# Attention run between the convolution's products, modulation moved to the merging stage, and a nine-step prefix pipeline

### What does this kernel compute?

```python
def gla_recurrence(q, k, v, la, S0):
    ...
    def step(S, inp):
        qb, kb, vb, lb = inp
        bcum = jnp.cumsum(lb, axis=1)
        ...
        o = (jnp.einsum('bhij,bjhv->bihv', scores, vb)
             + jnp.einsum('bihd,bhdv->bihv', qb * jnp.exp(bcum), S))
        blast = bcum[:, -1]
        S = (jnp.exp(blast)[..., None] * S
             + jnp.einsum('bjhd,bjhv->bhdv', kb * jnp.exp(blast[:, None] - bcum), vb))
        return S, o
...
def token_mixer(h, S0, conv_prev, ...):
    z = h @ w_in
    q, k, v, g, a, cb, cc, ch, ga, gb = jnp.split(z, ...)
    ...
    S_new, o = gla_recurrence(q, k, v, la, S0)
    o = o * lax.rsqrt(jnp.mean(o * o, axis=-1, keepdims=True) + EPS) * gla_norm_g
    o = o.reshape(Bn, L, GLA_VAL) * jax.nn.silu(g)
    y_a = o @ w_gla_out
    conv, new_buf = causal_conv(cc * ch, conv_prev, conv_w, conv_b)
    y_b = (cb * conv) @ w_conv_out
    merged = jax.nn.sigmoid(ga) * y_a + jax.nn.sigmoid(gb) * y_b
    return merged @ w_o, S_new, new_buf

def layer(x, c, S0, conv_prev, p):
    mod = (c @ w_mod + b_mod)[:, None, :]
    sh1, sc1, g1, sh2, sc2, g2 = jnp.split(mod, N_MOD, axis=-1)
    h = rmsnorm(x, norm1_g) * (1 + sc1) + sh1
    m, S_new, buf = token_mixer(h, S0, conv_prev, ...)
    x = x + g1 * m
    h = rmsnorm(x, norm2_g) * (1 + sc2) + sh2
    gt, upv = jnp.split(h @ w_ffn_in, 2, axis=-1)
    x = x + g2 * ((jax.nn.silu(gt) * upv) @ w_ffn_out)
    return x, S_new, buf
```

### Which lines change?

Three parts. (1) The GLA tile is cut into finer steps (A scores, V values, S state product, O output, U state update, N norm statistics, F gating, C transposes) that span four tiles, and they are run between the half-steps of the convolution by `spread`; GLA and convolution share PSUM banks 2, 3, 6 and 7 for their products, banks 0, 1 and 4, 5 being kept for O and for A/S. Scratch buffers move so that the convolution's output no longer overlies them, the convolution keeps two ring rows in place of its full input, and its taps are computed before the third product. (2) The late modulation runs in the merging stage: one y group, then one modulation step, and the residual gains are computed on 3 rows and spread over partitions by a selector product. (3) The prefix and the norms become nine steps, in each of which the transposes and gates of the next block, the state of the last one, the keys of this one and the row norms of the one after the next are stepped in turn.

```diff
+        xnP, r_xnP = ring("xnP", B0, 2048, 16, "pre")
...
+        Sbfs = view(C0 + 17408, 4096).rearrange("p (s h v) -> p s h v", s=2, h=NH)
+        r_Sbfs = [mreg("Sbfs%d" % s, [(C0 + 17408 + s * 2048, C0 + 17408 + (s + 1) * 2048)], "gla") for s in range(2)]
+        s0s, r_s0s = ring("s0s", C0 + 21504, 4096, 2, "gla", F32)
+        Xs = view(C0 + 29696, 4096, F32)
+        r_X = mreg("X", [(C0 + 29696, C0 + 33792)], "gla")
+        sTm, r_sTm = ring("sTm", D0 + 40960, 1024, 2, "gla")
+        kdtm, r_kdtm = ring("kdtm", D0 + 43008, 1024, 2, "gla")
+        ogb, r_ogb = ring("ogb", U0, 2048, 2, "gla")
+        vtm, r_vtm = ring("vtm", U0 + 4096, 2048, 2, "gla")
+        ojunk = view(U0 + 14336, 2048)
...
+        ubr, r_ubr = ring("ubr", U0 + 8192, 2056, 2, "conv", F32)
+        NU4 = 2 + GRP[4][1] - 64 + 34 * 2
+        ub4 = view(U0 + 12304, NU4 * 4, F32)
+        r_ub4 = mreg("ub4", [(U0 + 12304, U0 + 12304 + NU4 * 4)], "conv")
...
+        def merge(gens):
+
+            lists = [g for g in gens if g is not None]
+            while lists:
+                for g in list(lists):
+                    try:
+                        next(g)
+                    except StopIteration:
+                        lists.remove(g)
+
+        def spread(gens):
+
+            todo = [[g, n, 0] for g, n in gens]
+            while todo:
+                e = min(todo, key=lambda x: (x[2] + 0.5) / x[1])
+                try:
+                    next(e[0])
+                    e[2] += 1
+                except StopIteration:
+                    todo.remove(e)
...
         def mod_tm_gen():
...
+            cp(sel[0:3, 0, :], identf[0:3, 0:1].broadcast_to([3, 128]), [r_identf], [r_sel])
+            cp(sel[0:3, 1, 0:32], identf[0:3, 1:2].broadcast_to([3, 32]), [r_identf], [r_sel])
+            cp(sel[0:3, 1, 32:64], identf[0:3, 2:3].broadcast_to([3, 32]), [r_identf], [r_sel])
             for six, gB, r_gB, bo in ((2, gB1, r_gB1, 0), (5, gB2, r_gB2, D)):
+                dma("sp", grow[0:3, 1, :], bcp_d[0:3, bo:bo + D], [], [r_grow[1]])
+                for k in range(KT):
+                    u = wrow(w_mod[k * 128:(k + 1) * 128, six * D:(six + 1) * D])
+                    for hf in range(2):
+                        mm(psf(6 + hf)[0:3, :], cTb[:, k, :], u.row(hf * 512, 512), k == 0, k == KT - 1, [r_cTb, u.reg], [r_ps[6 + hf]])
+                    yield
+                for hf in range(2):
+                    tt(grow[0:3, 0, hf * 512:(hf + 1) * 512], psf(6 + hf)[0:3, :], grow[0:3, 1, hf * 512:(hf + 1) * 512], ALU.add, [r_ps[6 + hf], r_grow[1]], [r_grow[0]])
+                yield
                 for ty in range(2):
+                    for hf in range(2):
+                        b = 6 + hf
+                        mm(psf(b)[0:R, :], sel[0:3, ty, 0:R], grow[0:3, 0, hf * 512:(hf + 1) * 512], True, True, [r_sel, r_grow[0]], [r_ps[b]])
+                        act(gB[0:R, ty, hf * 512:(hf + 1) * 512], psf(b)[0:R, :], AF.Copy, [r_ps[b]], [r_gB[ty]])
+                    yield
...
+        def norm_a(i):
+            tiles = blk_tiles(i)
...
+                xo = rot("xnP", 16)
...
-        def pre_front(pb, wk):
+        def pre_gate(pb):
...
+        def mbank():
+            return [2, 3, 6, 7][rot("mbank", 4)]
...
-        def gla_V(t, wv):
+        def gla_V(t, wv, hf):
...
-        def gla_B(t):
...
+        def gla_S(t, s):
+            R = tile_cols(t)[1]
+            vi, si = gst[t]["vi"], gst[t]["si"]
+            p0, p1 = (0, R) if s is None else (32 * s, 32 * s + 32)
+            for h in range(NH):
+                mm(psf(4 + h // 2)[:, (h % 2) * 256:(h % 2 + 1) * 256], kdtm[si][p0:p1, h * 128:(h + 1) * 128], vtm[vi][p0:p1, h * 256:(h + 1) * 256], True, True,
+                   [r_kdtm[si], r_vtm[vi]], [r_ps[4 + h // 2]])
...
+        def gla_O(t):
             c0, R = tile_cols(t)
             vi, si = gst[t]["vi"], gst[t]["si"]
+            gst[t]["ob"] = [0, 1]
+            for h in range(NH):
+                bo = gst[t]["ob"][h // 2]
...
+        def gla_U(t):
+
+            for h in range(NH):
+                pv = psf(4 + h // 2)[:, (h % 2) * 256:(h % 2 + 1) * 256]
+                if t == 0:
+                    tt(S32[:, h, :], S32[:, h, :], pv, ALU.add, [r_S32[h], r_ps[4 + h // 2]], [r_S32[h]])
                 else:
+                    stt(S32[:, h, :], S32[:, h, :], eb[:, h, t - 1:t], pv, ALU.mult, ALU.add, [r_S32[h], r_eb[h], r_ps[4 + h // 2]], [r_S32[h]])
...
+        def gla_N(t):
+
+            R = tile_cols(t)[1]
...
+            gst[t]["so"] = so
+            for h in range(NH):
+                if t < NPT - 1:
+                    act(Sbf[:, h, :], S32[:, h, :], AF.Copy, [r_S32[h], r_eb[h]], [r_Sbf[h]], scale=eb[:, h, t:t + 1])
+                bo = gst[t]["ob"][h // 2]
+                act(ojunk[0:R, h * 256:(h + 1) * 256], psf(bo)[0:R, (h % 2) * 256:(h % 2 + 1) * 256], AF.Square, [r_ps[bo]],
+                    [r_ojunk[h], r_ssqo[so]], accum_out=ssqo[0:R, so, h:h + 1])
+                if h == 1:
+                    yield
...
+            yield
+
+        def gla_F(t):
+            R = tile_cols(t)[1]
+            so, oi = gst[t]["so"], rot("og", 2)
+            gst[t]["og"] = oi
+            for h in range(NH):
+                bo = gst[t]["ob"][h // 2]
+                stt(ogb[oi][0:R, h * 256:(h + 1) * 256], psf(bo)[0:R, (h % 2) * 256:(h % 2 + 1) * 256], rstdo[0:R, so, h:h + 1],
+                    gsg[t][0:R, h * 256:(h + 1) * 256], ALU.mult, ALU.mult, [r_ps[bo], r_rstdo[so], r_gsg[t]], [r_ogb[oi]])
...
         def gla_gen(wv):
             order = [16] + list(range(NPT))
             n = len(order)
+
+            def at(i):
+                return order[i] if 0 <= i < n else None
+
+            for step in range(n + 3):
+                a, b, c, d = at(step), at(step - 1), at(step - 2), at(step - 3)
+                if a is not None:
+                    gla_A(a)
+                if c is not None:
+                    gla_F(c)
+                yield
+                if a is not None:
+                    gla_V(a, wv, 0)
+                    yield
+                    gla_V(a, wv, 1)
+                    yield
+                if b is not None:
+                    if b == NPT:
+                        gla_O(b)
+                        for s in range(2):
+                            gla_S(b, s)
+                            gla_X(s)
+                    else:
+                        gla_S(b, None)
+                        gla_O(b)
+                        gla_U(b)
+                    if d is not None:
+                        gla_C(d)
+                    yield
+                    yield from gla_N(b)
+                elif d is not None:
+                    gla_C(d)
+                    yield
+            for h in range(NH):
+                act(S32[:, h, :], S32[:, h, :], AF.Copy, [r_S32[h], r_eb[h]], [r_S32[h]], scale=eb[:, h, NPT - 1:NPT])
+
+
+        def conv_gen(bank):
...
+                def taps(g):
+                    c0, n = GRP[g]
+                    ci = rot("tmpB", NT4)
+                    cx, r_cx = tmpB[:, ci, :], r_tmpB[ci]
+                    npr = n if g < 4 else n4
+                    U, ru = (ubr[g % 2], [r_ubr[g % 2], r_vecs]) if g < 4 else (ub4, [r_ub4, r_vecs])
+                    act(cx[:, 0:npr], U[:, 0:npr], AF.Identity, ru, [r_cx], scale=w[0], bias=bb)
+                    stt(cx[:, 0:npr], U[:, 1:1 + npr], w[1], cx[:, 0:npr], ALU.mult, ALU.add, ru + [r_cx], [r_cx])
+                    stt(cx[:, 0:npr], U[:, 2:2 + npr], w[2], cx[:, 0:npr], ALU.mult, ALU.add, ru + [r_cx], [r_cx])
...
-                    yield
-                cv(4)
+                    cx, r_cx = taps(g)
+                    yield
+                    cv(g, cx, r_cx)
+                    if g == 3:
+                        cx, r_cx = taps(4)
+                    yield
+                cv(4, cx, r_cx)
                 yield
 
...
+        run(norm_a(1))
+        run(norm_t(0))
+        run(pre_gate(0))
+        NBK = NPB + NG
+        for s_ in range(NBK):
+
+            ga_ = [norm_t(s_ + 1)] if s_ + 1 < NBK else []
+            if s_ + 1 < NPB:
+                ga_.append(pre_gate(s_ + 1))
+            merge([chain(*ga_),
+                   pre_state(s_ - 1) if 0 <= s_ - 1 < NPB else None,
+                   pre_keys(s_, wk) if s_ < NPB else None,
+                   norm_a(s_ + 2) if s_ + 2 < NBK else None])
...
-        interleave(gla_gen(wv), chain(mod_fm_gen([(2, 3, 2), (3, 4, 3)]), mod_tm_gen()))
+        conv = conv_gen(mbank)
+        gla = gla_gen(wv)
+        spread([(gla, 114), (conv, 80)])
...
-        run(conv_gen())
...
-        run(y_gen())
+
+        def ybank():
+            return rot("ybank", 6)
+
+        merge([y_gen(ybank), chain(mod_tm_gen(), mod_fm_gen([(2, 3, 2), (3, 4, 3)], ybank))])
```

More of the change, by code:

```diff
@@ L297, in ring @@
             return vs, rs
-        xnP, r_xnP = ring("xnP", B0, 2048, 8, "pre")
-        xnP2, r_xnP2 = ring("xnQ", D0 + 24576, 2048, 4, "pre")
```

(140 more changed lines are left out.)

113 lines of the change are left out of this document (37 added, 76 removed).

### What did one profiled run look like?

One profiled execution on the slowest core, in us unless ns is written; L12 is line 12 of the kernel. 1 busy time (PEld: TensorE's weight loads), 2 busy tenths in 40 slices (PEclk: granted clock), 3 DMA queues, 4 the chain that ended last, 5 costly groups with the idle time before them and its releaser, 6 DMA issues.

```text
span 1569.4 us, 22700 instructions; the slowest of 8 cores (1561.1 to 1569.4 us)
## 1 busy us (share of the span) xinstructions
PE 1352.2 (86%) x7580; PEld 713.7 (45%) x7676; DVE 722.5 (46%) x1261; ACT 520.5 (33%) x1131; POOL 109.7 (7%) x208
## 2 busy tenths in 40 slices
PE   0477669996664775999999999999999999999997
PEld 0333334543341343555555555555555544555543
DVE  1456547642453464666643333397222354222387
ACT  2545557432441343232321111188111100111233
POOL 2100000001001001000000000101000001000000
PEclk9988769998776987999999999999999999999999
DMA  9931120206424204222121221363222203421122
GB/s 203 171 108 54 55 87 15 34 8 88 94 41 59 43 1 81 41 41 35 29 47 28 37 45 28 61 215 55 41 41 39 30 1 47 68 41 31 38 121 101
DMA packets 43233, 94.21 MB, mean 60 GB/s; under 512 B 5264, under 2 KB 8224, under 8 KB 43120
## 3 DMA queue, kind: packets, MB, share of 16 engines
q0 software_dynamic: 29264, 53.02, 22.3%
q1 hardware_dynamic: 13856, 39.74, 7.7%
HBM read 135.49 MB, written 10.25 MB: 93 GB/s over the span
## 4 chain that ended last, share of the span: by engine, by line
PE 72%; ACT 10%; DVE 7%; issue 6%; DMA 5%; POOL 0%; ACTq 0%; DVEq 0%; POOLq 0%; SPq 0%
PE psum L460 69%; ACT sb_arena L443 7%; DVE sb_arena L446 3%; DMA sb_wring<-wfm 3%; PE psum L463 2%; DVE sb_arena L454 2%; ACT sb_tmpB L443 1%; DMA sb_arena<-xp 1%; DMA sb_wring<-w_mod 1%; DMA sb_wring<-w_in 1%; DVE sb_arena L457 1%; ACT sb_rstd L443 1%; DVE sb_arena L450 1%; ACT sb_rstdo L443 1%; ACTq L170 0%
## 5 line engine op out<-in xcount | busy, mean ns | idle before, releaser
L460 PE MATMUL psum<-sb_arena,sb_wring 128*128 128x384 bf16 (+3 forms) x4405 | 801.9, 342 | 4.6 <-DVE sb_arena L446 2.0
L460 PEld LDWEIGHTS psum<-sb_arena,sb_wring 128*128 128x128 bf16 x4448 | 431.6, 97 | 368.1 <-issue 8.3
L460 PE MATMUL psum<-sb_wring,sb_arena 128*128 128x512 bf16 (+2 forms) x1615 | 374.8, 387 | 44.3 <-DVE sb_arena L457 16.0
L443 ACT ACTIVATE sb_tmpB<-psum 128x384 f32<-128x384 f32 (+1 forms) x264 | 140.2, 532 | 595.4 <-PE psum L460 556.5
L460 PEld LDWEIGHTS psum<-sb_wring,sb_arena 128*128 128x128 bf16 (+1 forms) x1660 | 163.0, 101 | 243.9 <-issue 73.3
L446 DVE TENSOR_TENSOR sb_arena<-psum,sb_tmpB 128x384 bf16<-128x384 f32 (+4 forms) x214 | 123.8, 586 | 282.2 <-PE psum L460 265.7
L446 DVE TENSOR_TENSOR sb_arena<-psum,sb_arena 128x512 f32<-128x512 f32 (+6 forms) x164 | 120.5, 736 | 80.2 <-PE psum L460 73.0
L433 POOL DMA_DIRECT2D sb_wring<-wfm x140 | 75.4, 541 | 799.8 <-PE psum L460 760.9
L463 PE MATMUL psum<-sb_identb,sb_arena 128*128 128x128 bf16 (+2 forms) x636 | 64.7, 256 | 68.3 <-DVE sb_arena L450 26.4
L446 DVE TENSOR_TENSOR sb_tmpB<-psum,sb_tmpB 128x384 f32<-128x384 f32 (+2 forms) x80 | 47.7, 598 | 148.4 <-PE psum L460 146.5
L460 PE MATMUL psum<-sb_arena 128*128 128x256 bf16 (+4 forms) x400 | 83.3, 361 | 24.9 <-DVE sb_arena L454 20.6
(11 more groups left out here) (88 smaller groups left out, 533.8 us busy)
## 6 DMA issues: line engine op xcount, KB each, us to landing
sb_wring<-wfm POOLq DMA_DIRECT2D x140, 256.0 KB, 4.9
sb_arena<-xm SPq DMA_DIRECT2D x32, 512.0 KB, 7.8
sb_arena<-xp SPq DMA_DIRECT2D x16, 512.0 KB, 11.1
ym<-sb_arena SPq DMA_DIRECT2D x16, 512.0 KB, 2.6
sb_wring<-w_ffn_out POOLq DMA_DIRECT2D x22, 256.0 KB, 4.4
sb_wring<-w_in POOLq DMA_DIRECT2D x16, 256.0 KB, 11.5
sb_wring<-w_mod POOLq DMA_DIRECT2D x16, 256.0 KB, 5.4
sb_wring<-w_o POOLq DMA_DIRECT2D x8, 256.0 KB, 4.6
```

The lines of the kernel that those rows point to most:

```text
L443: return P.op("act", lambda e: e.activation(out=out, in_=in_, func=func, **kw), reads=reads, writes=writes)
L460: return P.op("pe", lambda e: e.matmul(out, lhsT=lhsT, rhs=rhs, start=start, stop=stop), reads=reads, writes=writes)
```

### What were the times without the change?

| | |
|---|---|
| median of 3 runs (lowest to highest) | 1575.71 us (1572.96 to 1578.52) |
| profiled execution: time, span | 1570.98 us, 1569.4 us |
| PE (TensorE matmul) busy | 1352.2 us, 86% of the span |
| DVE (VectorE) busy | 722.5 us, 46% |
| ACT (ScalarE) busy | 520.5 us, 33% |
| mean granted TensorE clock, all cores | 0.936 to 0.941 of full speed |
| chain that ended last | PE 72%, ACT 10%, DVE 7%, issue 6%, DMA 5% |

### Faster or slower?

Run time went down by 6.2%.

The changed kernel takes 1477.09 us (median of 4 runs, 1476.55 to 1477.37) against 1574.34 us for the one before, a ratio of 0.9382 with a 95% interval of 0.9356 to 0.9408. In some executions of some kernels some cores ran at a lower clock and the time was longer; such executions are left out of every time and ratio here. Head of its page: busy time, TensorE and clock by slice, and the chain that ended last.

The account below looks back on a forecast made before the run. It took GLA to be bound by TensorE waiting on VectorE/ScalarE chains and modulation weights, and the convolution by always-busy TensorE. Its sum was 1576 - 122 + 40 - 25 = 1469 us, forecast as 1470, range 1430 to 1525.

Parts of the forecast that it names:

- -122 for GLA with convolution: GLA and convolution stages: run together they take 280 us in place of 402, so 122 us less.
- +40 for the merging stage: Merging stage, already full on TensorE (281 of 282 us): moved modulation products and weight loads add 40 us.
- -25 for the prefix: Prefix, TensorE busy 107 of 166 us: overlapping blocks saves about 25 us.
- TensorE has 90 + 168 = 258 us: Joint GLA and convolution: TensorE's work at full clock, after some 25 us of modulation leaves GLA's 113 us.
- 22 us of stalls: Joint GLA and convolution: 22 us added to TensorE's 258 because only four PSUM banks are shared.
- the strongest way to the other side: Joint stage: in-order VectorE queue delays banks, TensorE's clock falls, convolution grows towards 300 us, total near 1590; slower 0.03.
- the narrow products: Moved modulation in the merging stage: 256 narrow products at 0.042 us each, costing 11 us.
- the 32 wide ones: Moved modulation in the merging stage: 32 wide products costing 7 us.
- the selector: Merging stage: the product spreading residual gains over partitions costs some 4 us.
- the term for weights: Merging stage: 32 extra weights in the 13-slot ring expose loads of 4 to 7 us in about four columns, +18 us.
- The limit named for it: Prefix: the four input buffers still tie each step to a load, limiting the saving of about 25 us.

### Why was the prediction right on the time and wrong on the largest cause?

The forecast was 1470 us within 1430 to 1525, and the kernel takes 1477. Its three terms had the right signs and were each too large: -122 for GLA with convolution (measured -106), +40 for the merging stage (+29) and -25 for the prefix (-18). The second error offsets part of the other two, so that the total came within 7 us is in part luck.

**The main cause.** Even without the modulation, each GLA tile was bound by a loop of 10.0 us between VectorE and ScalarE (state update, norm statistics on ScalarE, gating on VectorE), and the change shortened the step to 7.32 us. With GLA run alone ahead of the convolution, but in its new steps, the kernel took 1491 us. Putting back the place of the gating alone cost some 20 us there (8.64 us per tile), putting back the form of the state update alone 24 us (8.63 us per tile). That is 44 of the 97 us gained, and 7.32 plus what each edit adds to a step is 9.95, about the old step. In the new steps TensorE's products take as long per tile as that loop, so both bind. The rest: the modulation's move 21 us (the kernel before with that alone took 1551.0 against 1572.0 us), the nine-step prefix 15 us (undone alone: 1492.4 against 1477.1), and the interleaving 14 us (1491.0 against 1477.1). These sum to 94, each measured by itself and not all on the same kernel.

**The step that failed.** The forecast put 122 us on GLA with convolution, because "TensorE has 90 + 168 = 258 us" of work and the convolution's products would fill its waits, with 22 us of stalls: 280 us for both. The stage takes 299 us, so the size was 15% too good; but the reason fails: the fill is worth 14 us. (TensorE is busy for 274 us in it and idle for 25, against 258 and 22 in the forecast.) The forecast took the tile loop as it was and asked only what could run beside it. The trace of before already had the loop: an addition on VectorE, then a run of ScalarE operations, then TensorE idle until the gating was done (57.9 us of its waits in the stage). The order of operations in the diff told that the copy of the transposes and the mask left this loop. Of the 405 us that GLA (231) and convolution (174) took before, 53 went when the modulation left (GLA 178 us with that moved alone) and 45 more with the finer steps (133 us). Run one after the other in the new form both take 313 us, 180 of them for the convolution, 4.1 of these a wait for a VectorE copy at its end; interleaved they take 299.

**Why the fill gave little.** With GLA alone in its new steps TensorE is already busy 103 of 133 us, so only some 30 us were left to fill. VectorE does its work in program order, and the convolution's operations stand in the same queue. With the gating put back into the tile's own step the interleaved kernel took 1508 to 1511 us, against 1510 to 1513 without interleaving, a difference within the noise: TensorE waited 27.7 us in 13 stops for VectorE's copies, where the changed kernel has 6.5 us in 5. The forecast named a danger of this kind, the in-order VectorE queue, as the strongest way to the other side, with 1590 us; here it cost 31 us, some 20 of which the same edit costs without interleaving. The Trainium skill, "TensorE: Matmul & The Clock Gate", section "Architectural detail: the array is 16× 32×32, not 1× 128×128", says that the queues of ScalarE and VectorE are strictly first in, first out; the trace agrees, with a copy of 0.68 us that starts 8.7 us after its input was ready, behind a gating of 2.25 us, while a product waits for it. The Trainium skill, "Perfetto Trace Analysis", section "Optimizing Scalar/DVE Operations", says that where these engines are not saturated but cause gaps elsewhere, breaking instructions up may let work end sooner; here the update by head in place of one addition of 1.24 us is worth 24 us, together with the new place of the scalings on ScalarE; the two were not separated.

**The merging stage** was put at +40 us and measured +29. The products cost 22.9 us, as forecast in sum (22 us), though its parts were not: the narrow products are 128 and took 5.5 us, not 256 and 11, the 32 wide ones took 9.5 us, not 7, and the selector took 7.9 us, not 4. Mis-sized was the term for weights, 18 us for a stall in each of four columns: the chain shows one, of 6.7 us, and TensorE idles 4.3 us in the whole stage. The 2 us that remain may be the clock, a mean of 0.98 where it was 1.00.

**The prefix** was put at -25 us and measured -18 in the trace, -15 by undoing the order alone. The limit named for it, steps tied to a load of input rows, is there: the chain that ended last waits 4.4 and 6.9 us for such loads at the last steps.

**Not settled:** whether the finer steps would be worth 44 us beside the modulation in its old place was not tried, nor what the interleaving gives with the old state update.

### What carries over to other kernels?

Before counting what a waiting engine could do meanwhile, find the loop that makes it wait, and write down the operations on it: moving two short copies out of it and splitting one addition by head was worth three times the interleaving here. In a loop that goes to another engine and back, place the work that does not depend on the answer between the question and the answer, and the consumer of the answer one step later. Before interleaving a second stage, see which waits of the first stand in the in-order queues that both share: here the interleaving paid only with the gating moved out of the tile's own step.

### What did the runs show of the hardware that was not expected?

Interleaving gave no gain clear of noise (1508 to 1511 us against 1510 to 1513) while VectorE gated each tile in the tile's own step, and 14 us with the gating one step later. And the clock came back without the fill. From 400 to 480 us, in the middle of the GLA stage, first with the old steps (modulation moved alone), then with the new steps run just as alone (length; busy time of TensorE, its weight loads, VectorE, ScalarE and GpSimd; then the granted clock, the DMA share and GB/s):

```profile
400.00:480.00 80.00, 59.01 (x352) 34.26 (x352) 46.55 (x93) 40.60 (x128) 0.00 (x0) 0.84 0.00 1
```

```profile
400.00:480.00 80.00, 66.99 (x483) 39.28 (x482) 58.25 (x121) 50.30 (x176) 0.00 (x0) 1.00 0.00 1
```

With the old steps, in which TensorE stops for 1.9 to 2.8 us once per tile, the granted clock is 0.84, a mixture of 1.2 and 2.4 GHz; with the new ones, whose stops are 0.5 us at most, it is 1.00. With the gating put back it was 0.91 in the same stretch, with the old state update 0.98. How much of the 44 us is the clock's was not measured by itself; but the steps of 8.64 and 8.63 us are close to the 8.7 and 8.6 us worked out ahead from VectorE's and ScalarE's durations alone.
